# Routing of a mixture of experts: in one piece behind the norm loop, or pair by pair inside it

**Profiler page.** The page is one execution under the profiler, slowest core; times in us unless marked ns, Lnnn a source line. Parts: engine busy times, 40 slices in busy tenths (PEclk is TensorE's granted clock), DMA queues, the critical chain, the costliest instruction groups (busy, mean ns, idle before and its releaser), DMA issues. The chain is left out here.

```text
span 2525.4 us, 32797 instructions
## 1 busy us (share of the span) xinstructions
PE 2215.4 (88%) x9500; PEld 1696.9 (67%) x9501; DVE 1801.6 (71%) x1745; ACT 1290.5 (51%) x1220; POOL 473.4 (19%) x365
## 2 busy tenths in 40 slices
PE   5998887876499999999999999999999999999990
PEld 2755445666177777778778778777877777788770
DVE  4544222645187979887887898889779787988895
ACT  2334412212255666655655665666566665555661
POOL 1000000001512122211311321231131232111313
PEclk8998898885599999999999999999999999999995
DMA  7221122326387999887997997899799898977997
GB/s 254 84 67 67 59 84 91 108 97 244 123 288 257 321 305 340 281 295 253 307 350 241 308 333 268 285 338 353 249 302 343 293 327 270 341 242 256 308 356 263
DMA packets 321054, 628.25 MB, mean 249 GB/s; under 512 B 26246, under 2 KB 37510, under 8 KB 321018
## 3 DMA queue, kind: packets, MB, share of 16 engines
q1 hardware_dynamic: 303178, 576.56, 66.2%
q0 software_dynamic: 15520, 47.01, 8.0%
q10 hardware_dynamic: 2320, 4.21, 0.5%
HBM read 586.62 MB, written 41.09 MB: 249 GB/s over the span
## 5 line engine op out<-in xcount | busy, mean ns | idle before, releaser
L1501 DVE TENSOR_TENSOR wlo<-rawB,whi 128x2048 fp32r<-128x2048 f32 x216 | 491.8, 2286 | 142.4 <-ACT whi L1009 142.4
L1501 DVE TENSOR_TENSOR wlo<-rawA,whi 128x2048 fp32r<-128x2048 f32 x219 | 498.8, 2287 | 110.8 <-ACT whi L1009 109.6
L1923 PE MATMUL bank<-whi,xTh 128*128 128x512 f32 x1152 | 461.8, 401 | 18.8 <-issue 10.2
L1009 ACT ACTIVATE whi<-rawB 128x2048 fp32r<-128x2048 f32 x216 | 408.4, 1910 | 123.6 <-ACTq L1063 37.8
L1009 ACT ACTIVATE whi<-rawA 128x2048 fp32r<-128x2048 f32 x219 | 415.3, 1911 | 104.7 <-PE bank L1921 89.3
L1925 PE MATMUL bank<-whi,xTl 128*128 128x512 f32 x1152 | 455.8, 396 | 0.0
L1924 PE MATMUL bank<-wlo,xTh 128*128 128x512 f32 x1152 | 455.4, 395 | 0.0
L428 POOL DMA_INDIRECT acc_d<-y_sb,idx_s x52 | 98.7, 1898 | 1267.1 <-ACT y_sb L1104 1182.1
L1923 PE MATMUL bank<-whi,HTh 128*128 128x512 f32 x576 | 238.6, 414 | 38.0 <-DVE HTl L1587 38.0
L1923 PEld LDWEIGHTS bank<-whi,xTh 128*128 128x128 f32 x1152 | 217.1, 188 | 79.4 <-issue 14.0
L1925 PEld LDWEIGHTS bank<-whi,xTl 128*128 128x128 f32 x1152 | 217.4, 189 | 51.0
(11 more groups left out here) (278 smaller groups left out, 3269.9 us busy)
## 6 DMA issues: line engine op xcount, KB each, us to landing
rawA<-in_expert_w_dram SPq DMA_DIRECT2D x219, 1024.0 KB, 7.9
rawB<-in_expert_w_dram SPq DMA_DIRECT2D x219, 1024.0 KB, 8.4
b1s<-in_expert_b_dram SPq DMA_DIRECT2D x148, 256.0 KB, 8.1
rawA<-in_w_ada_dram SPq DMA_DIRECT2D x24, 1024.0 KB, 6.1
h_d<-T SPq DMA_DIRECT2D x9, 512.0 KB, 2.9
rawA<-in_w_in_dram SPq DMA_DIRECT2D x8, 512.0 KB, 5.9
rawA<-in_w_out_dram SPq DMA_DIRECT2D x4, 1024.0 KB, 5.2
T<-in_x_dram SPq DMA_DIRECT2D x16, 256.0 KB, 2.7
```

What stands on the lines that cost most here:

```text
L1009: A(unit_hi(v), src, ACT.Copy).then_inc(e_hi, 1)
L1501: V.tensor_tensor(unit_lo(v), (rawA if v % 6 < 3 else rawB)[:, v % 3, :], unit_hi(v).bitcast(f32), ALU.subtract).then_inc(e_lo, 1)
L1923: mm(dst, ah[:, k0 + k, :], wh, start=first, stop=False)
```

**Starting point.**

| what | value |
| --- | --- |
| median of three executions | 2526.45 us (2524.93 to 2527.32) |
| profiled execution, its own time | 2527.35 us |
| its span in the trace | 2525.4 us |
| TensorE busy | 2215.4 us, 88% of the span |
| VectorE busy | 1801.6 us, 71% |
| ScalarE busy | 1290.5 us, 51% |
| GpSimd busy | 473.4 us, 19% |
| last matmul of the output projection starts | 551.38 us |
| first matmul of the expert loop starts | 696.50 us |

**Task.**

```python
h = rms_norm(x, norm2_g) * (1.0 + scale2) + shift2
logits = h @ router_w + router_b
top_logits, top_idx = lax.top_k(logits, 4)
top_w = jax.nn.softmax(top_logits, axis=-1)
# every (token, expert) pair gets a slot; the pairs of one expert are consecutive
for each expert e, for each block of its tokens:
    g, u = split(h[tok] @ w1[e] + b1[e])
    y = ((min(u) + 1) * g * sigmoid(1.702 g)) @ w2[e] + b2[e]
    out[tok] += top_w * y
x = x + gate2 * out
```

**Modification.** The squares of x1 are taken in the output projection's loop, half a tile at a time, and GpSimd adds the halves. The loop of the second norm is one of pairs of tiles: VectorE forms h2 of two tiles, then places an earlier pair (`locate`) and chooses the experts of another (`choose`). A slot's address is now made of the expert and the rank of the pair in that expert, not of the expert's start, so the table has 386 columns in place of 114, and each pass reads its column's number from a third row of the pass table. GpSimd issues the same 32 indirect transfers, eight for each pair of tiles. The pass table reaches its place through three matmuls with the identity and one copy, without memory. The b2 term is multiplied as float32r with 96 contracted rows (high, low and high part) in place of float32 with 32. Buffers are placed by address.

```diff
-    NBLK = 2 * (NPASS + 1)
+    PER = -(-SEQ // PASS)
+    NCOL = 2 * PER * E + 2
...
+            eng.wait_ge(s_rc, INIT)
+            eng.dma_start(slot_d.rearrange("(p b) c -> p b c", p=P), init_tab).then_inc(s_tab0, 16)
             for t in range(TT):
+                if t == 2:
+                    eng.wait_ge(s_o, 6 * TT)
+                    for a in range(3):
+                        eng.dma_start(b2r[E * a:E * a + E, :], b2[0]).then_inc(s_b2, 16)
                 if t < 2:
                     eng.wait_ge(s_x1[t], 16 * TT)
+                if t < 2:
+                    eng.wait_ge(s_sq2, 2 * TT - 1 + t)
                 if t >= 2:
                     eng.wait_ge(s_g0, t - 1)
-                    eng.wait_ge(s_sq2, t - 1)
                 eng.dma_start(T[:, t % 2, :], x1_d[P * t:P * t + P, :]).then_inc(s_x2[t % 2], 16)
                 if t >= 1:
                     store_h2(eng, t - 1)
...
-            eng.wait_ge(s_r, R_PASS)
-            eng.dma_start(pass_d, pcoli).then_inc(s_pt, 16)
-            eng.wait_ge(s_pt, 16)
-            eng.dma_start(pass_tab[0:1, :], pass_d[0:NPASS + 1, :].rearrange("p c -> (p c)").rearrange("(a n) -> a n", a=1))\
-               .then_inc(s_ptl, 16)
-
             eng.wait_ge(s_scat, 16 * TT * TOPK)
-            eng.dma_start(T[:, 3, 0:2 * NBLK].bitcast(i32).rearrange("p (b c) -> p b c", c=2),
-                          slot_d.rearrange("(p b) c -> p b c", p=P)).then_inc(s_tab, 16)
-
-
-            eng.wait_ge(s_ptl, 16)
+            eng.dma_start(tab[:, :, :], slot_d.rearrange("(p b) c -> p b c", p=P)).then_inc(s_tab, 16)
+            eng.wait_ge(s_pt, 1)
             with eng.Fori(0, NPASS // GROUP) as g:
-                live = eng.value_load(pass_tab[0:1, ds(2 * GROUP * g + 1, 1)], min_val=0, max_val=2)
...
-            for t in range(TT):
-                pool.wait_ge(s_sq2, t + 1)
-                power(rs[:, t:t + 1], ss[:, t:t + 1], 1.0 / D, s_rp2, 2 * t, 1)
...
+            def place(t):
+                pool.wait_ge(s_loc, t // 2 + 1)
+                if t == 0:
+                    pool.wait_ge(s_tab0, 16)
+                for n in range(TOPK * t, TOPK * t + TOPK):
+                    pool.indirect_dma_start(slot_d, bass.IndirectOffsetOnAxis(ap=loci[:, n:n + 1].bitcast(u32), axis=0),
+                                            pair[:, n, :], None).then_inc(s_scat, 16)
+            for t in range(TT):
+                pool.wait_ge(s_sq2, TT + t + 1)
+                pool.tensor_tensor(ss[:, t:t + 1], ssn[:, 0, t:t + 1], ssn[:, 1, t:t + 1], ALU.add).then_inc(s_ssn, 1)
+                pool.wait_ge(s_ssn, t + 1)
+                power(rs[:, t:t + 1], ss[:, t:t + 1], 1.0 / D, s_rp2, 2 * t, 1)
+            pool.wait_ge(s_o, 6 * TT)
+            pool.memset(zt[:, :], 0.0).then_inc(s_rc, 1)
+            for t in range(TT):
+                place(t)
 
...
+            def square_x1(i):
+                n, t = divmod(i, TT)
+                act.wait_ge(s_od, 4 * i + 4)
+                if i:
+                    act.wait_ge(s_sq2, i)
+                A(acc[:, 0, :], T[:, i % 2, BANK:2 * BANK], ACT.Square, accum_out=ssn[:, n, t:t + 1]).then_inc(s_sq2, 1)
...
+                if i >= 1:
+                    square_x1(i - 1)
+            square_x1(2 * TT - 1)
...
+            def b2_out(t):
+                for n in range(2):
+                    i = 2 * t + n
+                    act.wait_ge(s_b2m, i + 1)
+                    if t:
+                        act.wait_ge(s_b2d[n], 16 * t)
+                    elif n == 0:
+                        act.wait_ge(s_sq2, 2 * TT)
+                    A(stage[:, n, :], bk[2 + n][:, :], ACT.Copy).then_inc(s_b2c, 1)
+                    act.wait_ge(s_b2c, i + 1)
+                    act.dma_start(acc_d[P * t:P * t + P, BANK * n:BANK * n + BANK], stage[:, n, :])\
+                       .then_inc(s_b2d[n], 16)
+            NP = TT // 2
+            for j in range(NP + 4):
+                for t in (2 * j - 4, 2 * j - 3):
+                    if 0 <= t < TT:
+                        softmax(t)
+                for t in (2 * j, 2 * j + 1):
+                    if t < TT:
+                        copy_h2(t)
+                if j == 2:
+                    act.wait_ge(s_b2, 48)
+                    for i in range(2):
+                        act.wait_ge(s_adad[i], 16 * ((len(ADA) - NOW) // 2))
+                    A(b2S[:, :], b2r[:, :], ACT.Copy).then_inc(s_b2h, 1)
+                for t in (2 * j - 8, 2 * j - 7):
+                    if 0 <= t < TT:
+                        b2_out(t)
+                if 0 <= j - 3 < NP:
+                    wd_copy(j - 3)
+                if j == NP + 1:
+                    act.wait_ge(s_o, 6 * TT)
+                    for v in range(3):
+                        hi(0, v)
             def x_hi(p, blk):
...
+            def choose(j):
+                two = slice(2 * j, 2 * j + 2)
+                n = slice(2 * TOPK * j, 2 * TOPK * j + 2 * TOPK)
+                for t in (2 * j, 2 * j + 1):
+                    dve.wait_ge(s_lgm, t + 1)
+                    V.tensor_tensor(lg[:, t, :], bk[4 + t % 2][:, 0:E], rb, ALU.add).then_inc(s_lgd, 1)
+                for t in (2 * j, 2 * j + 1):
+                    dve.wait_ge(s_lgd, t + 1)
+                    link(V.max(v8[:, t, :], lg[:, t, :]))
+                V.tensor_tensor(dv[:, two, :], v8[:, two, 0:TOPK], v8[:, two, 0:1].to_broadcast([P, 2, TOPK]),
+                                ALU.subtract).then_inc(s_dv, 1)
+                for t in (2 * j, 2 * j + 1):
+                    link(V.max_index(i8[:, t, :], v8[:, t, :], lg[:, t, :]))
+                link(V.tensor_copy(i8f[:, two, :], i8[:, two, 0:TOPK]))
+                link(V.tensor_tensor(OH[:, n, :], iotaE.rearrange("p (a e) -> p a e", a=1).to_broadcast([P, 2 * TOPK, E]),
+                                     i8f.rearrange("p t k -> p (t k)")[:, n].rearrange("p (n a) -> p n a", a=1)
+                                     .to_broadcast([P, 2 * TOPK, E]), ALU.is_equal))
+                link(V.tensor_reduce(msk, OH[:, n, :].rearrange("p (t k) e -> p t e k", k=TOPK), AX.X, ALU.add))
+                V.tensor_copy(maskb[:, two, :], msk).then_inc(s_mask, 1)
+            def locate(j):
+                two = slice(2 * j, 2 * j + 2)
+                n = slice(2 * TOPK * j, 2 * TOPK * j + 2 * TOPK)
+                flat4 = lambda ap: ap.rearrange("p t k -> p (t k)")[:, n]
+                dve.wait_ge(s_rank, 2 * j + 2)
+                for a in range(2):
+                    na = slice(TOPK * (2 * j + a), TOPK * (2 * j + a) + TOPK)
+                    link(V.tensor_tensor(sel[:, TOPK * a:TOPK * a + TOPK, :], OH[:, na, :],
+                                         bk[7][:, E * a:E * a + E].rearrange("p (a e) -> p a e", a=1)
+                                         .to_broadcast([P, TOPK, E]), ALU.mult))
+                link(V.tensor_reduce(slf[:, n], sel, AX.X, ALU.add))
+                link(V.tensor_copy(sli[:, n], slf[:, n]))
...
+                link(V.scalar_tensor_tensor(loci[:, n], remi[:, n], float(NCOL), blki[:, n], ALU.mult, ALU.add))
+                link(V.tensor_tensor(loci[:, n], loci[:, n], parti[:, n], ALU.add))
+                dve.wait_ge(s_re, 2 * j + 2)
+                link(V.reciprocal(rsm[:, two], sm[:, two]))
+                link(V.tensor_tensor(w4[:, two, :], w4[:, two, :], rsm[:, two].rearrange("p (t a) -> p t a", a=1)
+                                     .to_broadcast([P, 2, TOPK]), ALU.mult))
+                V.tensor_scalar(pair[:, n, 1].bitcast(f32), flat4(w4), 0.5, None, ALU.mult)
+                V.scalar_tensor_tensor(loci[:, n], flat4(i8f), float(2 * PER), loci[:, n], ALU.mult, ALU.add)\
+                 .then_inc(s_loc, 1)
+                if j:
+                    dve.wait_ge(s_wdt, j)
+                link(V.tensor_tensor(sel, OH[:, n, :], flat4(w4).rearrange("p (n a) -> p n a", a=1)
+                                     .to_broadcast([P, 2 * TOPK, E]), ALU.mult))
+                link(V.tensor_reduce(Wd, sel.rearrange("p (t k) e -> p t e k", k=TOPK), AX.X, ALU.add))
+                link(V.tensor_copy(WdR[:, :, 0:2, :], Wd.rearrange("p t (a e) -> p t a e", a=1)
+                                   .to_broadcast([P, 2, 2, E])))
+                V.tensor_tensor(WdR[:, :, 2, :], Wd, WdR[:, :, 0, :].bitcast(f32), ALU.subtract).then_inc(s_wd, 1)
+            dve.wait_ge(s_rc, CONSTS)
+            V.tensor_copy(pair[:, :, 0].rearrange("p (t k) -> p t k", k=TOPK),
+                          tok.rearrange("p (t a) -> p t a", a=1).to_broadcast([P, TT, TOPK]))
+            for j in range(TT // 2 + 2):
+                for t in (2 * j, 2 * j + 1):
+                    if t < TT:
+                        h2_tile(t)
+                if 0 <= j - 2:
+                    locate(j - 2)
+                if 0 <= j - 1 < TT // 2:
+                    choose(j - 1)
+                if j == 3:
+                    dve.wait_ge(s_b2h, 1)
```

(237 more changed lines are left out.)

180 lines of the change are left out of this document (65 added, 115 removed).

**Effect.** New time over old: 0.9835, so faster.

The kernel after takes 2485.02 us (median of four executions, 2481.51 to 2489.28), the kernel before 2525.69 us in the same comparison: a ratio of 0.9835, with a 95% interval of 0.9822 to 0.9847, so 41 us less (39 to 45). The forecast was 2492 us. The profiled execution of the kernel after took 2485.07 us, its span in the trace is 2483.1 us.

The account below looks back on a forecast made before the run. It took one chain, not an engine's sum, to bound the 145.1 us between output projection and expert loop; starting that loop at about 662 instead of 696.5 gave 2526 - 34 = 2492 us, range 2480 to 2506.

Parts of the forecast that it names:

- The routing laid beside the norm loop: Between output projection and expert loop: last pair's addresses out at about 623 us instead of 627, table read at about 638, not 674.
- Its estimates of VectorE's work: In the norm loop: 8 x 2.5 us of h2 work, 3 us for each choose, 5.5 us for each locate.
- The about 2 us for the squares: In the norm loop: the wait for squares, about 2 us, falls away.
- The last link: From the table's read to the expert loop's first matmul: stays 22.4 us, plus 1 us for the wider table; start about 662.
- The bias sums should finish at about 645, just ahead of the gather: Before the expert loop: the bias (b2) sums, which ran beside the transfers, spread from the norm loop's end on, finish about 645 us.
- The risk that the forecast set at 5 to 10 us: At the expert loop's start: if bias sums or VectorE's first weight splits hold it, 5 to 10 us of gain go.
- Its 1829 us shift as a whole: From the expert loop's first matmul to the end: the 1829 us start earlier, with their length unchanged.
- The way to the slower side: In some 36 passes: GpSimd's register loads delay each gather and scatter over 1 us, eating 34 us, ending 2535; slower 0.03.

**Why the prediction was right in its sum, and where it was wrong.**

The main cause of the measured outcome is that the 32 indirect transfers to the slot table run beside the norm loop instead of behind it. With all of the change but this, the transfers held until the last addresses are out, the kernel took 2507.17 us instead of 2485.02, and the stage between output projection and expert loop was 146.5 us long, about as long as before (145.1), instead of 120.2. The second cause, of about 17 us, is the placement of buffers: the kernel before with nothing but a gap of 96 bytes in memory took 18.1 us less. The two together, 24.9 us of the stage and 17.6 us between the spans of before with and without the gap, make the 42 us between the traces.

- **The routing laid beside the norm loop: right.** The forecast had the last pair's addresses out 71.6 us after the output projection's last matmul (623 less 551.4) and the table read 86.6 us after it; measured were 73.5 and 84.9. Its estimates of VectorE's work held: the first choose took about 3.0 us of work (3 forecast), the first locate 5.5 us (582.2 to 587.7), h2 2.5 us a tile. The about 2 us for the squares were not won: the first h2 (x1 normalized for the router and the experts) began 9.7 us after the last matmul instead of 10.1, since x1 took longer to arrive (5.3 us from issue to the first use, 4.0 to the square before). In front of it in the queue is now the write of the initial table, 386 KB; that this is the reason is argued, not shown.
- **The last link, from the read of the table to the first matmul of the expert loop, taken at its old 22.4 us plus 1 for a wider table: wrong, mis-sized by 11.9 us.** It measured 35.3 us. From the read to the issue of the gather 6.5 us passed instead of 2.9, with GpSimd's copy of the indices at 3.32 us instead of 0.18 while VectorE subtracted. The gathered rows landed 11.2 us after that instead of 8.3. TensorE's first transpose came 7.7 us after the landing instead of 0.1, since the b2 sums held it. From there to the first matmul it was 9.9 instead of 11.1.
- **"The bias sums should finish at about 645, just ahead of the gather": wrong.** They finished at 657.0, 110 us after the output projection instead of 94. Each of two staging buffers is free only when its write has landed. Writes issued from 624 to 635 us landed after 2.0 to 2.1 us; those issued at 641.1 and 644.4, behind the loads of weights that begin at 635.56, took 9.9 and 9.0, and one copy waited 6.63 us. With the transfers held to the end, and these loads with them until 671.0, the same two buffers had the sums done at 644.1. So the forecast left out that an earlier read of the table also brings the loads of weights forward, onto the sums. That the loads and not the gather issued beside them slow the writes is argued, not shown. With four staging buffers the sums ended at 637.3 and TensorE started at 653.2 instead of 657.1. The risk that the forecast set at 5 to 10 us was the likely case. With the sums out of the way the first splits of weights (VectorE forms their low parts by subtraction) came earlier and fell on GpSimd's last transfers, the table was read 5.9 us later, and the loop started only 3.9 us earlier.
- **"Its 1829 us shift as a whole", said of the expert loop and the final norm: wrong.** From the first matmul of the expert loop to the end 1816.1 us passed, 12.8 less, and the output projection ended 4.6 us earlier. The loop's matmuls follow each other every 229.3 ns instead of 232.6. The forecast read "buffers are placed by address" as without effect on the time. The gap of 96 bytes in the kernel before, which gives its tiles the new offset from a multiple of 128, took 18.1 us off. Two builds of the kernel after that differ by 32 bytes in the address of the six stationary tiles alone took 2501.19 and 2480.05 us.
- **The way to the slower side, more register loads on GpSimd in each pass: did not come.** The loop became shorter, and in the kernel before with the gap of 96 bytes, which has no such loads, it took 1755.9 us against 1756.0.

So 2492 us lay near 2485.02 because two errors had opposite signs: the stage gained 24.9 us where 34 were forecast, and placement gave 17 us that no term had.

The Trainium skill, page "SBUF — State Buffer", section "Who interferes with whom", says that a VectorE instruction with two inputs in SBUF contends with a GpSimd instruction that reads SBUF, and calls the port pair that they share an exclusive lock. The trace agrees for the copy of the indices: 3.32 us, until 0.05 us behind the last subtraction, and 0.18 us with four staging buffers and 0.19 with the transfers held to the end, where it came clear of them. The same section tells of a probe in which a `tensor_tensor` on VectorE did not stall a DMA issued by GpSimd; here the measurement decides otherwise. One transfer of 0.96 us took 7.69 beside 6.67 us of such subtractions in the kernel with four staging buffers, and 6.73 with the transfers held to the end; both ended 0.8 us behind the last subtraction.

**What to carry to other kernels.**

When work in the middle of a chain is taken out, size anew what ran beside it: here the b2 sums, which had been done within 47 us of transfers, became what holds the start, and freeing them set VectorE against GpSimd. Ask also what the earlier end lets go: here the loads of weights came forward with the read of the table. A change that also moves buffers is two changes: rerun the old kernel with a gap that gives the new addresses before the gain is booked on the reordering. Transfers that need only a part of the input can begin when that part is there: here this alone brought the expert loop 26 us forward and the whole 22 us, with no instruction made faster.

**What the hardware showed that was not expected.**

The spacing of 128x128 by 512 float32r matmuls hangs on where the operands lie; the granted clock between 700 and 2400 us was 0.99 to 1.00 in each of the builds. The spacing was 232.6 and 233.3 ns with the stationary tiles 32 bytes over a multiple of 64, and 229.1 to 229.3 ns at multiples of 64 in three builds, but 231.7 ns in a fourth where the stationary tiles and the last units of weights both lay at multiples of 128. Which relation of addresses makes the difference stays open. That ScalarE and VectorE write weights beside it does not: in the kernel before the spacing was 232.5 ns with neither of them writing weights and 233.3 with both, in the kernel after 229.6 and 229.2. The Trainium skill, page "TensorE: Matmul & The Clock Gate", section "Wait — 56ns, not 53.3ns?", gives 215.7 ns for matmuls of 512 columns back to back; the spacings here, with a load of new stationary weights before each matmul, are all above it.

GpSimd did not get in between one VectorE subtraction and the next either: the transfer of otherwise 0.96 us that took 7.69 lasted past three subtractions, 6.67 us together, and not past one.
